# An eight-core transformer step: modulation loads queued, key transposes moved, rstd by Ln and Exp

### What does this kernel compute?

```python
def rmsnorm(x, g):
    y = x * lax.rsqrt(jnp.mean(x * x, axis=-1, keepdims=True) + EPS)
    return y * g
def modulate(x, g, shift, scale):
    return rmsnorm(x, g) * (1 + scale) + shift
def swiglu(h, w_in, w_out):
    gate, up = jnp.split(h @ w_in, 2, axis=-1)
    return (jax.nn.silu(gate) * up) @ w_out
# one layer; mod = silu(c) @ ada_w[l] + ada_b[l], nine vectors of 1024
h = modulate(x, npre[0], mod[0], mod[1])
x = x + 0.5 * mod[2] * rmsnorm(swiglu(h, fw_in[0], fw_out[0]), npost[0])
h = modulate(x, npre[1], mod[3], mod[4])
z = h @ w_in                       # q, k, v, f, g
o = concat([attention(q, k, v), fourier_mix(f), gmlp_mix(g)])
x = x + mod[5] * rmsnorm(o @ w_out, npost[1])
h = modulate(x, npre[2], mod[6], mod[7])
x = x + 0.5 * mod[8] * rmsnorm(swiglu(h, fw_in[1], fw_out[1]), npost[2])
```

### What does the change do?

`MG` holds a queue of generators instead of one. The modulation of the second sublayer is no longer computed ahead of the first one, but queued and stepped in it, followed by that of the third; while two generators are queued, a step is taken at every weight tile instead of every third, and at every output tile instead of every second. The transposes of the cached keys move from the start of the layer into the layer's first feed-forward, behind weight tile 6 of 11. And rstd becomes exp(-0.5 ln(mean + eps)), both on ScalarE, in place of Sqrt on ScalarE and a reciprocal on VectorE; the rstd of the gated unit in the mixer keeps its Sqrt.

```diff
-        MG = {'gen': None}
+        MG = {'q': [], 'busy': False}
         def mod_step():
-            if MG['gen'] is not None:
+            while MG['q']:
                 try:
-                    next(MG['gen'])
+                    next(MG['q'][0])
+                    break
                 except StopIteration:
-                    MG['gen'] = None
+                    MG['q'].pop(0)
+            MG['busy'] = len(MG['q']) > 1
         def mod_drain():
-            while MG['gen'] is not None:
+            while MG['q']:
                 mod_step()
         def emit_mod(l, s):
-            MG['gen'] = mod_gen(l, s)
+            MG['q'].append(mod_gen(l, s))
             mod_drain()
             return (l * 3 + s) % 3
...
             t1 = P.tmp()
-            P.op('act', act(tmpf[:, t1, :], psb(b), AF.Sqrt, bias=epsc[:], scale=1.0 / D),
+            P.op('act', act(tmpf[:, t1, :], psb(b), AF.Ln, bias=epsc[:], scale=1.0 / D),
                  reads=(('ps', b), 'eps'), writes=(('tmp', t1),))
-            P.op('dve', lambda e, t1=t1: e.reciprocal(out=psb(rb), in_=tmpf[:, t1, :]),
+            P.op('act', act(psb(rb), tmpf[:, t1, :], AF.Exp, scale=-0.5),
                  reads=(('tmp', t1),), writes=(('ps', rb),))
...
-                    if th == 0 and hook_every and (dc % hook_every) == hook_every - 1:
+                    if th == 0 and hook_every and ((dc % hook_every) == hook_every - 1 or MG['busy']):
                         mod_step()
...
                   'c_gb', writes=('gbb',))
+
+        def kct_transposes():
             b = P.psum()
             fns = []
             for kb in range(2):
...
-                if g % 3 == 1:
+                if g % 3 == 1 or MG['busy']:
                     mod_step()
+                if g == 6 and i == 0:
+                    kct_transposes()
...
         mbs = {0: emit_mod(0, 0)}
         if NSUB > 1:
-            mbs[1] = emit_mod(*seq(1))
+            mbs[1] = 1
+            MG['q'].append(mod_gen(*seq(1)))
...
-                MG['gen'] = mod_gen(l2, s2)
+                MG['q'].append(mod_gen(l2, s2))
```

### Where does the old version spend its time?

One profiled execution on the slowest core, in us unless ns is written; L12 is line 12 of the kernel. 1 busy time (PEld: TensorE's weight loads), 2 busy tenths in 40 slices (PEclk: granted clock), 3 DMA queues, 4 the chain that ended last, 5 costly groups with the idle time before them and its releaser, 6 DMA issues.

```text
span 4127.6 us, 53822 instructions; the slowest of 8 cores (4061.7 to 4127.6 us)
## 1 busy us (share of the span) xinstructions
PE 3157.6 (77%) x19552; PEld 1552.6 (38%) x19552; DVE 1446.3 (35%) x2160; ACT 1265.4 (31%) x2007; POOL 576.8 (14%) x783
## 2 busy tenths in 40 slices
PE   2697577679769757778879877776976976766797
PEld 2243235434334323533334333452433433344343
DVE  0213415531331342653142152455215115355414
ACT  1312416431221242642122133464113114355311
POOL 1012011111201101111121110111111111011111
PEclk6798789889889878989989988898988988899899
DMA  9679581367957947155995996406797797313569
GB/s 172 80 86 128 77 128 18 34 79 92 126 73 90 127 71 129 19 64 72 100 129 72 100 110 110 68 13 72 102 106 85 102 108 91 76 27 35 78 67 122
DMA packets 744850, 354.68 MB, mean 86 GB/s; under 512 B 435728, under 2 KB 730000, under 8 KB 744592
## 3 DMA queue, kind: packets, MB, share of 16 engines
q0 software_dynamic: 732208, 325.22, 68.7%
q1 hardware_dynamic: 12384, 26.02, 1.8%
HBM read 655.42 MB, written 20.97 MB: 164 GB/s over the span
## 4 chain that ended last, share of the span: by engine, by line
PE 50%; DMA 20%; DVE 11%; issue 9%; ACT 9%; POOL 0%; DVEq 0%; ACTq 0%; POOLq 0%; SPq 0%
PE psum_all L268 48%; DMA sb_ring<-ffn_w_out 8%; DMA sb_ring<-ada_w 6%; DVE sb_st L695 4%; ACT sb_Pb L281 3%; DVE psum_all L384 2%; DMA nv<-sb_stage 2%; DMA sb_kctok<-ck 2%; ACT L281 2%; PE psum_all L271 1%; ACT sb_PT L281 1%; DVE sb_tmpf L284 1%; DMA sb_Tt<-tb 1%; DMA sb_ring<-w_out 1%; ACT sb_tmpf L281 1%
## 5 line engine op out<-in xcount | busy, mean ns | idle before, releaser
L268 PE MATMUL psum_all<-sb_Y,sb_ring 128*128 128x512 bf16 x6400 | 1487.4, 396 | 243.9 <-ACT sb_Y L281 61.5
L268 PEld LDWEIGHTS psum_all<-sb_Y,sb_ring 128*128 128x128 bf16 x6400 | 641.8, 101 | 1078.0 <-issue 388.8
L268 PE MATMUL psum_all<-sb_actT,sb_ring 128*128 128x512 bf16 x3328 | 790.9, 400 | 147.4 <-DMA sb_ring<-ffn_w_out 135.0
L284 DVE TENSOR_TENSOR sb_actT<-sb_tmpf,psum_all 128x512 bf16<-128x512 f32 x352 | 241.5, 688 | 991.1 <-PE psum_all L268 953.0
L268 PEld LDWEIGHTS psum_all<-sb_actT,sb_ring 128*128 128x128 bf16 x3328 | 335.1, 102 | 587.1 <-issue 245.0
L281 ACT ACTIVATE sb_tmpf<-psum_all 128x512 f32<-128x512 f32 x352 | 209.3, 597 | 945.5 <-PE psum_all L268 945.3
L295 DVE COPY sb_Y<-psum_all 128x512 f32<-128x512 f32 x192 | 128.3, 688 | 625.1 <-PE psum_all L268 625.1
L281 ACT ACTIVATE sb_Pb<-psum_all,sb_st 128x896 bf16<-128x896 f32 x256 | 258.0, 1008 | 200.5 <-DVE sb_st L695 153.6
L226 POOL DMA_DIRECT2D sb_ring<-ffn_w_in x176 | 154.1, 885 | 1145.1 <-PE psum_all L268 1139.9
L695 DVE TENSOR_REDUCE sb_st<-psum_all 128x1 f32<-128x896 f32 x256 | 269.4, 1082 | 67.1 <-PE psum_all L268 64.5
L235 POOL DMA_DIRECT2D sb_ring<-ffn_w_out x128 | 172.1, 1344 | 721.6 <-PE psum_all L268 706.7
(11 more groups left out here) (85 smaller groups left out, 2516.0 us busy)
## 6 DMA issues: line engine op xcount, KB each, us to landing
sb_ring<-ffn_w_in POOLq DMA_DIRECT2D x176, 512.0 KB, 10.1
sb_ring<-ffn_w_out POOLq DMA_DIRECT2D x128, 704.0 KB, 15.3
sb_ring<-ada_w POOLq DMA_DIRECT2D x72, 1024.0 KB, 16.6
sb_ring<-w_in POOLq DMA_DIRECT2D x16, 1024.0 KB, 14.5
sb_ring<-dft POOLq DMA_DIRECT2D x16, 1024.0 KB, 13.5
sb_ring<-w_out POOLq DMA_DIRECT2D x64, 256.0 KB, 5.7
sb_Tt<-tb POOLq DMA_DIRECT2D x32, 288.0 KB, 4.2
nk<-sb_stage SPq DMA_DIRECT2D x32, 256.0 KB, 2.1
```

The costliest lines, as they stand in the source:

```text
L268: return lambda e: e.matmul(out, lhsT=lhsT, rhs=rhs, start=start, stop=stop)
L284: return lambda e: e.tensor_tensor(out=out, in0=in0, in1=in1, op=op)
```

### How long did it take before?

| | before |
|---|---|
| time, median of 3 runs (lowest to highest) | 4144.87 us (4112.01 to 4265.78) |
| the profiled execution | 4129.2 us |
| span of its slowest core / of all eight | 4127.6 / 4061.7 to 4127.6 us |
| TensorE, VectorE, ScalarE, GpSimd busy (slowest core) | 77%, 35%, 31%, 14% |
| packets of the GpSimd DMA queue, share of 16 engines' span | 68.7% |
| chain that ended last | PE 50%, DMA 20%, DVE 11%, issue 9%, ACT 9% |
| table loads on ScalarE | 110, 141.1 us |

### What happened to the run time?

The edit saved 4.2% of the run time.

The changed kernel takes 3954.55 us (median of ten runs, lowest 3937.71), against 4138.67 us before (median of ten, lowest 4103.92). The ratio is 0.9576, with a 95% interval of 0.9533 to 0.9620: about 175 us less. (Medians and lowest times stand here; a ratio leaves out executions in which one die ran at a lower granted clock. Chips differ by about a per cent, so runs are compared by their ratio to the kernel before on the same chip.)

A forecast was written before the change was run, and what follows sets the result against it. It held that TensorE waits rather than computes in three stretches: head, key transposes and rstd. Gains of 43 + 45 + 45 = 133 us from near 4,130 leave 4,000 us, between 3,925 and 4,080.

The forecast's parts named there:

- three gains of 43, 45 and 45 us: Modulation tiles queued out of the head 43, key transposes moved 45, rstd by Ln and Exp 45; sum 133 us.
- two of four per sublayer sit at its boundary, where TensorE has nothing else: Of 48 rstd, 24 at sublayer boundaries count, each saving 2.65 us: 64 us before hiding.
- some hides: Part of the 64 us from boundary rstd was taken to hide, leaving 45 us.
- The condition on the tables: Ln and Exp must share one table; separate tables, at 1283 ns a load, would take back nearly all the rstd gain.
- the rstd term: At the norms, Exp of about 0.7 us replaces a 3361 ns reciprocal; 45 us gained at sublayer boundaries.
- a slower end at 4,190 us: Ln, Exp and Silu reload tables at every norm and added tiles stall the first feed-forward; slower given 0.04.
- The transposes: TensorE's 80.4 us wait for cached keys, in four places, goes; a little over half is gained: 45 us.
- The weight tiles, which were thought to set the pace next: Without the key wait, TensorE starts at the first feed-forward weight tile but goes at the pace of the tiles.
- The queue: Six modulation tiles leave the head and load under the first feed-forward: 53 less 10, 43 us gained.
- priced at 9 us: Head stretch from 54.1 us, about 53 us, taken as the later half of twelve modulation tiles: 9 us a tile.
- where 10 were allowed: Allowance taken off the head's 53 us; little was expected to stall in the first feed-forward's input stage.

### Why was the prediction right, and which of its terms were not?

The prediction said 4,000 us, between 3,925 and 4,080, as the sum of three gains of 43, 45 and 45 us. The kernel took 3954.55 us (ratio 0.9576, 0.9533 to 0.9620). The direction, the three mechanisms and the range held; the sum, 133 us against about 175 measured, was too small, and the main cause of the gain was put no higher than the others. The range, wide enough for gains of 50 to 205 us, covered that.

**The main cause is rstd.** With Sqrt and the reciprocal put back into the changed kernel, it rose by 109 us (some 21 us either way), the largest part of the gain. The price of one was right: Exp 601 ns in place of the reciprocal's 3361, 2.76 us each (2.65 was said). The step that failed is the count: "two of four per sublayer sit at its boundary, where TensorE has nothing else", of which "some hides".

First, none of those hides: with the reciprocal put back in the second token half alone (24 at the boundaries, each longer by the reciprocal and a hand-over of about 0.1 us, 83 us in all) the kernel rose by 86 us on the same chip. Yet TensorE does have something else there, the next sublayer's tiles of the first token half. But after 32 matmuls the four PSUM banks that the program gives it (buffers of one output tile each) are full, and the Silu that frees the first (at a mixer's start the copy of q) stands on ScalarE behind the squares of the residual, which wait for VectorE's updates and so for rstd. At the second layer's start TensorE's wait for that Silu is 7.64 us in the changed kernel and 11.14 us with the reciprocal.

Second, the other two of a sublayer are not free where TensorE's work beside them is short. In the mixers' output projection 32 matmuls last some 7 us beside a norm that lasts longer, and VectorE, which works in the order of the program, copies finished tiles only behind the norm. So eight more reciprocals are on the path there: with the reciprocal put back in the first half alone, the stretches of the traces behind them are longer by 3.5 us each, and by as much behind the very first rstd of all. The fifteen beside a feed-forward's output tiles cost nothing (20.7 us between two sums before and after).

That makes 33 of 48. At 2.76 us each, with the four table loads of 1.28 us that are gone, they come to 96 us, inside the interval of the 109. The trace of the kernel before could have told most of it: its page gives the reciprocal only 2% of the chain of waits, but followed through, the chain of the slowest core holds 29 of the 48, 97.8 us in all, the eight of the mixers among them and none beside a feed-forward's output tiles.

**The condition on the tables held.** The prediction made the rstd term depend on Ln and Exp sharing a table, with a slower end at 4,190 us if not. The loads went from 110 to 106: Ln and Exp take one load, and behind attention, whose Exp leaves that table in place, none. The Trainium skill, "ScalarE: Activation LUTs", section "Table sets: the hidden batching unit", names a set with both functions and says that ln and then exp take one load; this trace agrees. The Trainium skill, "ScalarE: Activation LUTs", section "What ACT_TABLE_LOAD costs", adds a drain of about 1380 ns to each load of about 1283 ns. The load has 1283 ns here too, but no such drain is to be seen: the Ln behind a load that began at 70.53 us began at 71.82, behind each of the 106 loads the next instruction begins within 12 ns, and 47 of the loads begin less than 50 ns behind the instruction ahead.

**The transposes were undersized**: 45 us said, 73 us timed when they were put back, but some 28 us either way, so that 45 is just inside; by the places in the traces where the kernels part it is 57 or 64 us, against one or the other of two traces of the changed kernel. The reading was right that the wait would not be gained whole: at the second layer a wait of 21.98 us for the keys became the one of 7.64 us for the Silu. But some seven or eight tenths of the 80.4 us were gained, not a little over half. The weight tiles, which were thought to set the pace next, had hardly a wait of their own (1.4 us in all on `ffn_w_in` in the changed kernel).

**The queue was oversized**: 43 us said; with the second sublayer's modulation put back at the head it was 31 us timed (some 22 either way, so that 43 is not excluded) and 22 or 28 by the places in the traces. A modulation tile was priced at 9 us because the 53 us from 54.1 us on were taken for six tiles; eight lie there. Six take 40 us, 6.65 each, and that is what the head gained. The first feed-forward then took back 12 to 17 us, where 10 were allowed. It did so where the prediction looked for it: its input stage stayed one piece (148.6 us for 145.70), and most of the loss came behind that, among the output tiles.

Two terms too small and one too large: they cancelled only in part. Put back one at a time, the three parts cost 213 us together, more than the 175 that all gained, but that excess of 38 us lies within its interval of some 45 us. The traces show some 6 us of true overlap: where a wait for the keys stands, a shorter rstd behind it gains nothing. Whether there is more stays open.

### What carries over to other kernels?

Before a slow VectorE operation is called hidden, look at how long TensorE's work beside it lasts and at what stands behind it in VectorE's order: the same reciprocal cost nothing beside 88 matmuls of 19 us and its full length beside 32 matmuls of 7 us. And count it in the whole chain of waits, which held 29 of 48 here, before its price is lowered by feel. Where a reciprocal of a square root feeds such a place, exp(-0.5 ln x) on ScalarE is worth its price if the table loads are counted, before and after, over the whole loop. A transpose that waits for a late load should stand where its result is needed soon, not where the load is issued: TensorE takes its instructions in the order of the program, and everything behind the transpose waits as well, 21.98 us at the second layer's start.

### What was not expected of the hardware?

A reciprocal of 128x512 in float32 takes VectorE 3361 ns (3360 to 3362 in all 48), five times a product of the same size (688 ns); Exp of the same tile takes ScalarE 601 ns. And behind attention's Exp no load stands ahead of Ln, so that the change took four table loads away. On the slowest core, before and after, no gap wider than 12 ns stands between a table load and the instruction behind it.
